# Turning keys, values and outputs by DMA in a two-layer DeltaNet and GLA trunk, with the output projection one step later

## What was changed

Keys, values, GLA keys and gated outputs are turned by 18 DMA transposes a step, issued from SP in one order; TB goes and its bank becomes a third rotating bank. The output projection of a chunk moves one step later, into the places of the Z and ZG projections, and these move to its old places. The norm's gain is multiplied into the rows of the output weights once a layer, by DVE. TT, vp and wT lose their second buffer. Weights arrive laid out by slab, with 16 KB in one piece for each partition.

```diff
-    out = 1 <= it <= NU
+    out = 2 <= it <= NU + 1
 ...
-    use("Z", a2)
+    use("OP0", out)
     use("CV0", a1)
     use("PJ2", a1)
     use("CV1", a1)
-    use("ZG", a2)
+    use("OP1", out)
     use("PJ3", a1)
     use("CV2", a1 and even)
-    use("OP0", out)
+    use("Z", a2)
     use("CV3", a1 and even)
-    use("OP1", out)
+    use("ZG", a2)
 ...
-        A = [ps("A0"), ps("A1")]
+        A = [ps("A0"), ps("A1"), ps("A2")]
-        TB = ps("TB")
 ...
+            def turn(out, in_, sem):
+                e.dma_start(out=out, in_=in_, transpose=True).then_inc(S[sem], 16)
+            def turn_k(c):
+                e.wait_ge(*a_read("CV1", 2 * (c // 2) - 2))
+                if c:
+                    e.wait_ge(S["kvp_ready"], c)
+                for h in range(4):
+                    turn(kt[:, h, :], kT[:, (c // 2) % 2, h, chunk_sl(c)], "kt_in")
+            def turn_v(c):
+                e.wait_ge(*a_read("CV1", 2 * (c // 2) - 1))
+                for h in range(4):
+                    turn(vt[:, h, :], vT[:, (c // 2) % 2, h, chunk_sl(c)], "vt_in")
+            def turn_kh(c):
+                e.wait_ge(*a_read("PJ3", 2 * (c // 2) - 1))
+                if c:
+                    e.wait_ge(S["kv_filled"], ktok_count(c) - 1)
+                for pr in range(2):
+                    turn(ktok[:, pr * 128:(pr + 1) * 128], kh[:, (c // 2) % 2, pr, chunk_sl(c)], "ktok_in")
+            def turn_o(c):
+                e.wait_ge(S["ogD_ready"], c + 1)
+                e.wait_ge(S["ogG_ready"], c + 1)
+                if c:
+                    e.wait_ge(*a_filled("OP1", c + 1))
+                for h in range(8):
+                    turn(oT[:, h, :], og[:, h, :], "oT_in")
+            for it in range(-1, LAST + 1):
+                n, r, q = it, it - 1, it - 2
+                if n + 1 < NU:
+                    turn_k(n + 1)
+                if 0 <= r + 1 < NU and (r + 1) % NCH < NCH - 1:
+                    turn_kh(r + 1)
+                if 0 <= r < NU:
 ...
+                    e.dma_start(out=xr[:, r % 2, :], in_=src[...]).then_inc(S["xr_in%d" % (r % 2)], 16)
+                if n + 1 < NU:
+                    turn_v(n + 1)
+                if 0 <= r < NU:
+                    turn_o(r)
+                if 0 <= q < NU:
 ...
+                    e.wait_ge(S["ln_done"], q + 1)
+                    e.dma_start(out=dst[...], in_=xr[:, q % 2, :]).then_inc(S["stored%d" % (q % 2)], 16)
 ...
-                e.dma_start(out=w_slab(l, s), in_=src).then_inc(w_in[(NSLAB * l + s) % NSLOT], 16)
+                e.dma_start(out=w_slab(l, s), in_=w_d[l, s]).then_inc(w_in[(NSLAB * l + s) % NSLOT], 16)
 ...
         def pe_prog(e):
-                    for h in range(4):
-                        e.transpose(tb[:, h * 128:(h + 1) * 128], kT[:, nb, h, ns], ident_bf[:])
-                    for h in range(4):
-                        ins = e.transpose(tb[:, 512 + h * 128:512 + (h + 1) * 128], vT[:, nb, h, ns], ident_bf[:])
 ...
-                    for pr in range(2):
-                        ins = e.transpose(tb[:, pr * 128:(pr + 1) * 128], kh[:, rb, pr, rsl], ident_bf[:])
 ...
-                    for h in range(8):
-                        ins = e.transpose(tb[:, h * 128:(h + 1) * 128], og[:, h, :], ident_bf[:])
 ...
         def act_prog(e):
-                    act(oT[:, 0:4, :], tb[:, 0:4, :], AF.Copy, scale=gain[:, 0, l:l + 1]).then_inc(S["oTd_ready"], 1)
-                    act(oT[:, 4:8, :], tb[:, 4:8, :], AF.Copy, scale=gain[:, 1, l:l + 1]).then_inc(S["oT_ready"], 1)
 ...
                     e.wait_ge(S["ot_ready"], r + 1)
+                    if r:
+                        e.wait_ge(S["oT_in"], 16 * 8 * r)
                     for h in range(4):
                         ins = act(og[:, h, :], ot[:, h, :], AF.Square, accum_out=ssq[:, h:h + 1])
 ...
         def dve_prog(e):
+            def scale_wo(l):
+                for half in range(2):
+                    for g in range(2):
+                        ws = w_slab(l, WO0_ + half)[:, 4 * g:4 * g + 4, :]
+                        ins = e.tensor_scalar(out=ws, in0=ws, scalar1=gain[:, g, l:l + 1], scalar2=None, op0=ALU.mult)
+                    ins.then_inc(S["wo_ready"], 1)
 ...
-                    tt(kG[:], h4(tb[:, 0:512]), col4(Ec[:, 0:4]), ALU.mult)
+                    e.wait_ge(S["kt_in"], 64 * (n + 1))
+                    e.wait_ge(S["vt_in"], 64 * (n + 1))
+                    tt(kG[:], kt[:], col4(Ec[:, 0:4]), ALU.mult)
```

More of the change, by code:

```diff
@@ L95, in build @@
     x_d = din("x", [T, D])
-    w_in_d = din("w_in", [DEPTH, D, D_IN])
+    w_d = din("w_slabs", [DEPTH, NSLAB, 128, KC, 512])
+    w8_d = din("w8_t", [128, DEPTH, KC, 24])
     conv_d = din("conv_wt", [128, DEPTH, 12, 4])
@@ L143, in build @@
         Ms = LL[0:64]
-        TT = sb("TT", [128, 2, 4, 128], BF16)
+        TT = sb("TT", [128, 4, 128], BF16)
         kG = sb("kG", [128, 4, 128], BF16)
         kdec = sb("kdec", [128, 2, 4, 128], BF16)
-        vp = sb("vp", [128, 2, 4, 128], BF16)
+        vp = sb("vp", [128, 4, 128], BF16)
         attn = sb("attn", [128, 2, 4, 128], BF16)
-        wT = sb("wT", [128, 2, 4, 128], BF16)
+        wT = sb("wT", [128, 4, 128], BF16)
         zb = sb("zb", [128, 4, 128], BF16)
@@ L158, in build @@
         ktok = sb("ktok", [128, 256], BF16)
+        kt = sb("kt", [128, 4, 128], BF16)
+        vt = sb("vt", [128, 4, 128], BF16)
         R32 = sb("R32", [128, 2, 128])
@@ L231, in a_bank, with x_turned, ktok_count @@
         def a_bank(name, it):
-            return A[A_USE[name, it] % 2]
+            return A[A_USE[name, it] % 3]
         def a_filled(name, it):
             k = A_USE[name, it]
-            return S["a%d_filled" % (k % 2)], k // 2 + 1
+            return S["a%d_filled" % (k % 3)], k // 3 + 1
         def a_read(name, it):
             k = A_USE[name, it]
-            return S["a%d_read" % (k % 2)], k // 2 + 1
+            return S["a%d_read" % (k % 3)], k // 3 + 1
         def a_sem(name, it, what):
-            return S["a%d_%s" % (A_USE[name, it] % 2, what)]
+            return S["a%d_%s" % (A_USE[name, it] % 3, what)]
+        def x_turned(x):
+            return a_read("XT", x - 4)
+        def ktok_count(r):
+            return r - r // NCH + 1
         def w_slab(l, s):
@@ L261, in sp_prog @@
             e.wait_ge(*w_loaded(0, GQK_))
[L262 to L282, removed]
@@ new lines, in load_ln @@
+            def load_ln(l):
+                if l:
+                    e.wait_ge(S["ln_done"], NCH * l)
+                e.dma_start(out=lng[:], in_=lng_d[l].partition_broadcast(128)).then_inc(S["ln_in"], 16)
+                e.dma_start(out=lnb[:], in_=lnb_d[l].partition_broadcast(128)).then_inc(S["ln_in"], 16)
+            for it in range(-1, LAST + 1):
[5 more added lines that the diff above has]
+                if 0 <= r < NU:
+                    src = x_d if layer(r) == 0 else x1_d
+                    c = r % NCH
+                    if r >= 2:
+                        e.wait_ge(S["stored%d" % (r % 2)], 16 * (r // 2))
+                    if layer(r):
+                        e.wait_ge(S["stored%d" % (r % 2)], 16 * ((r - NCH) // 2 + 1))
+                    e.dma_start(out=xr[:, r % 2, :], in_=src[c * 128:(c + 1) * 128, :]).then_inc(S["xr_in%d" % (r % 2)], 16)
+                if n + 1 < NU:
[3 more added lines that the diff above has]
+                if 0 <= q < NU:
+                    dst = x1_d if layer(q) == 0 else y_d
+                    c = q % NCH
+                    e.wait_ge(S["ln_done"], q + 1)
+                    e.dma_start(out=dst[c * 128:(c + 1) * 128, :], in_=xr[:, q % 2, :]).then_inc(S["stored%d" % (q % 2)], 16)
+                for l in layers:
+                    if it == (NCH * l + 1 if l else 0):
+                        load_ln(l)
@@ L344, in pool_prog @@
             load_x(3)
[L345 to L349, removed]
+            e.dma_start(out=w8[:], in_=w8_d).then_inc(S["w8_in"], 16)
+            e.dma_start(out=w2[:], in_=w2_d).then_inc(S["w2_in"], 16)
             load_w(0, GQK_)
@@ L418, in pool_prog @@
                     scaled_params()
+                if it == 16:
+                    e.wait_ge(*a_filled("Z", 15))
+                    load_w(1, WO0_)
+                    e.wait_ge(*a_filled("ZG", 15))
+                    load_w(1, WO1_)
                 if it == -3:
@@ L500, in pool_prog @@
                     e.tensor_copy(out=elast[:, b % 3], in_=src).then_inc(S["elast_ready"], 1)
+                if 0 <= it - 2 < NU:
+                    e.wait_ge(S["mv_ready"], it - 1)
+                    e.tensor_scalar(out=ve, in0=mv[:, 1:2], scalar1=EPS, scalar2=None, op0=ALU.add).then_inc(S["ve_ready"], 1)
+                    e.wait_ge(S["ve_ready"], it - 1)
+                    tt(rstd, ve, mhalf[:, 0:1], ALU.pow).then_inc(S["rstd_ready"], 1)
                 if 0 <= it + 2 < NU:
@@ L509, in pool_prog @@
                     tt(sqs[:, 1], qc, qc, ALU.mult).then_inc(S["sq_ready"], 1)
```

(171 more changed lines are left out.)

53 lines of the change are left out of this document (11 added, 42 removed).

## What the kernel has to compute

```python
def hybrid_layer(x, w_in, conv_w, ..., dn_norm_g, gla_norm_g, w_out, ln_g, ln_b):
    proj = einsum("btd,de->bte", x, w_in)
    dn_q, dn_k, dn_v, dn_z, dn_b, dn_a, g_q, g_k, g_v, g_z, g_r = _split(proj, IN_SIZES)
    q, k, v = silu(causal_short_conv(concat(dn_q, dn_k, dn_v), conv_w))   # q, k L2-normalised
    o_dn = gated_delta_rule_chunked(q, k, v, g, beta)
    o_dn = head_rms_norm(o_dn, dn_norm_g) * silu(dn_z)
    o_gla = gla_chunked(g_q, g_k, g_v, log_f)
    o_gla = head_rms_norm(o_gla, gla_norm_g) * silu(g_z)
    y = einsum("bte,ed->btd", concat(o_dn, o_gla), w_out)
    return layer_norm(DEEPNORM_ALPHA * x + y, ln_g, ln_b)
```

## The kernel as it stood

| | before |
|---|---|
| time, median of 3 runs | 1232.81 us |
| the profiled execution: time, span of its slowest core | 1231.72 us, 1230.2 us |
| spans of the 8 cores | 1212.3 to 1230.2 us |
| TensorE busy | 1111.0 us (90%) |
| DVE, ScalarE, GpSimd busy | 682.2 (55%), 668.0 (54%), 557.7 us (45%) |
| TensorE's share of the chain that ended last | 60% |
| DMA queues, share of 16 engines | software 16.8%, hardware 8.1% |

### Its profile

The page is one execution under the profiler, slowest core; times in us unless marked ns, Lnnn a source line. Parts: engine busy times, 40 slices in busy tenths (PEclk is TensorE's granted clock), DMA queues, the critical chain, the costliest instruction groups (busy, mean ns, idle before and its releaser), DMA issues.

```text
span 1230.2 us, 50392 instructions; the slowest of 8 cores (1212.3 to 1230.2 us)
## 1 busy us (share of the span) xinstructions
PE 1111.0 (90%) x19824; PEld 814.6 (66%) x19824; DVE 682.2 (55%) x1546; ACT 668.0 (54%) x1909; POOL 557.7 (45%) x875
## 2 busy tenths in 40 slices
PE   3679999999999999988989999999999999999873
PEld 2567676767777776666757777677777767676441
DVE  0124555566665646655555655646666565656554
ACT  1336555556655565555545655566465655555542
POOL 9534354445544444543535544454545345444222
PEclk9789999999999999989989999999999999999886
DMA  9996011111011111167154121111111011111100
GB/s 123 153 167 89 11 45 46 39 44 46 11 46 45 45 46 40 43 79 113 45 89 95 25 67 45 45 45 45 38 35 39 19 37 37 36 37 37 37 37 35
DMA packets 38292, 66.32 MB, mean 54 GB/s; under 512 B 6800, under 2 KB 25264, under 8 KB 38064
## 3 DMA queue, kind: packets, MB, share of 16 engines
q0 software_dynamic: 27552, 27.38, 16.8%
q1 hardware_dynamic: 10512, 35.72, 8.1%
HBM read 73.69 MB, written 16.78 MB: 74 GB/s over the span
## 4 chain that ended last, share of the span: by engine, by line
PE 60%; DVE 13%; issue 11%; ACT 10%; POOL 3%; DMA 2%; DVEq 0%; ACTq 0%; POOLq 0%
PE A L518 39%; PE I L518 12%; DMA w<-w_in 2%; PE P L518 2%; DVE V L1025 2%; DVE og L1028 2%; PE RO L518 2%; ACT L866 2%; ACT og L866 1%; PE A L853 1%; ACT ET L866 1%; DVE gB L1135 1%; PE TB L812 1%; DVE S L1028 1%; PE RA L518 1%
## 5 line engine op out<-in xcount | busy, mean ns | idle before, releaser
L518 PE MATMUL A<-xT,w 128*128 128x256 bf16 (+1 forms) x2176 | 278.8, 277 | 20.6 <-DMA w<-w_in 12.2
L518 PEld LDWEIGHTS A<-xT,w 128*128 128x128 bf16 (+1 forms) x2176 | 201.0, 99 | 58.0 <-issue 29.6
L518 PE MATMUL A<-w,xT 128*128 128x512 bf16 (+1 forms) x1024 | 197.6, 331 | 5.1 <-POOL w L336 3.7
L288 POOL TENSOR_TENSOR dgw<-ident,convw 128x1024 fp32r<-128x1024 f32 x96 | 182.0, 1895 | 0.0
L518 PEld LDWEIGHTS A<-w,xT 128*128 128x128 bf16 x1024 | 80.8, 98 | 80.6 <-issue 11.3
L518 PE MATMUL A<-raw,dgw 128*128 128x256 f32 x768 | 117.4, 296 | 12.6 <-issue 7.3
L518 PE MATMUL A<-w,oT 128*128 128x512 bf16 x512 | 125.3, 389 | 3.4 <-ACT oT L866 2.4
L518 PE MATMUL I<-V 32*32 32x32 f32 (+1 forms) x7168 | 102.3, 203 | 26.0 <-DVE V L1025 14.3
L518 PEld LDWEIGHTS I<-V 32*32 32x32 f32 x7168 | 87.8, 108 | 46.8 <-issue 41.3
L518 PEld LDWEIGHTS A<-raw,dgw 128*128 128x128 f32 x768 | 100.1, 194 | 19.5 <-issue 18.0
L1028 DVE SCALAR_TENSOR_TENSOR xr<-xr,A 128x512 f32<-128x512 f32 x64 | 44.0, 688 | 110.4 <-PE A L518 110.4
(11 more groups left out here) (179 smaller groups left out, 2392.2 us busy)
## 6 DMA issues: line engine op xcount, KB each, us to landing
xr<-x SPq DMA_DIRECT2D x32, 512.0 KB, 3.8
w<-w_in POOLq DMA_DIRECT2D x14, 1024.0 KB, 24.0
xa<-x POOLq DMA_DIRECT2D x32, 256.0 KB, 4.1
x<-xr SPq DMA_DIRECT2D x16, 512.0 KB, 2.8
y<-xr SPq DMA_DIRECT2D x16, 512.0 KB, 2.6
w<-w_out POOLq DMA_DIRECT2D x4, 1024.0 KB, 39.1
lng<-ln_g SPq DMA_DIRECT2D x2, 512.0 KB, 8.6
lnb<-ln_b SPq DMA_DIRECT2D x2, 512.0 KB, 11.1
```

The costliest lines, as they stand in the source:

```text
L288: return e.tensor_tensor(out=out, in0=in0, in1=in1, op=op)
L518: return e.matmul(out, lhsT=lhsT, rhs=rhs, start=start, stop=stop)
```

## A guess before measuring

The prediction took TensorE, busy for 90% of the span, to bound the steady part. It summed 1232.8 - 36 (transposes) - 5 (third bank) - 5 (start) + 8 (end) = 1195 us, said 1192 for fewer semaphores, range 1160 to 1245 us.

## Timing with the edit

Change in run time: +4.7%.

| | before | after |
|---|---|---|
| time, median of 4 runs | 1231.53 us | 1288.42 us |
| ratio | 1 | 1.0473 (95% interval 1.045 to 1.0495) |
| the profiled execution: time, span of its slowest core | 1231.72, 1230.2 us | 1290.48, 1288.9 us |
| TensorE, DVE, ScalarE busy | 1111.0, 682.2, 668.0 us | 1092.0, 748.1, 622.2 us |
| granted clock of the core shown | 0.968 | 0.937 |

kG is the first product that DVE makes of the turned keys, once a chunk; its start is a mark that both traces have, and the steps are measured from one kG to the next. Steps alternate: an odd step, that of an odd chunk, also has the scan of the GLA gates. The changes of the three stretches sum to the 58.7 us between the spans, so all three are longer.

A forecast was written before the change was run, and what follows sets the result against it.

The forecast's parts named there:

- TensorE saves 1.1 us a step, all of it on the path, 36 us.: Steady steps: 18 transposes leave TensorE, saving 1.1 us a step, 36 us over 32 steps, all on the path.
- Weights laid out by slab arrive earlier; 5 us gained at the start.: Start: TensorE idles 12.2 us until a weight slab lands; slabs laid out as read arrive somewhat earlier, gaining 5 us.
- The end gets 8 us longer.: End: the last output goes through DMA before its projection, eight transfers in one queue, adding 8 us.
- A transfer takes the queue less than 1.9 us, so 18 fit in a step.: Steady steps of 35.0 us: the 18 transposes fit if each takes the queue under about 1.9 us, expected through overlap.
- The rival of 1600 us: DMA queue: transposes follow singly at 2.6 us, 47 us a step, some 1600 us; chance of any slower result 0.22.
- The third bank, 5 us: Steady part: a third rotating bank can only take small waits away, counted as 5 us saved.
- fewer semaphores for TensorE, 3 us: TensorE has fewer semaphores to stop at, which lowered the forecast from 1195 to 1192 us.

## Looking back

### Why the prediction was wrong

It forecast 1192 us, faster; the kernel took 1288.42 us, 4.7% slower. The main cause is that the turned data now comes through shared resources, and the step that consumes it waits there for longer than TensorE saves. DVE reads the turned keys and values from SBUF while GpSimd works: holding GpSimd back in odd steps, and nothing else, brought the ratio to before from 1.0473 to 1.0229. And the first transposes stand between large weight packets: weights in pieces of 2 KB instead of 16 KB, and nothing else, brought it to 1.0287. Both together, with the transposes still on DMA, brought it to 1.0048.

- **"TensorE saves 1.1 us a step, all of it on the path, 36 us."** This is the step that failed in the steady part. In even steps it nearly held (36.5 to 35.5 us). Odd steps, which also have the scan of the GLA gates, went from 34.0 to 36.2 us. DVE's three products of the turned keys and values (kG, kdec, vp) used to read a PSUM bank, and ran in 0.68 us each beside GpSimd's work on the convolution weights. Now both their inputs lie in SBUF, and beside the same work vp takes 2.38 us. The gate scan behind it starts 1.9 us later, TensorE waits 1.72 us for a block of the triangular inverse, and then runs for a while at the lower of its two clock levels, 1.2 GHz (granted clock 0.95 over an odd step, 1.00 before). With GpSimd's work held back until DVE had done the scan, odd steps took 33.8 us and the time fell from 1288 to 1260 us. The Trainium skill, "SBUF — State Buffer", section "Who interferes with whom", states the rule: a DVE instruction with two SBUF inputs contends with GpSimd instructions that read SBUF. The trace agrees, and it holds for DVE's product with the identity too (1.16 us, and 4.06 us beside GpSimd). The prediction put this at nothing: it never looked at where DVE's operand would lie. The trace of the kernel before had the price already, in a DVE product that read SBUF there too: the gating of the DeltaNet output (og from ot and zD) took 2.86 us beside GpSimd's work on the weights, and 1.14 us in a step without.
- **All 1.1 us a step.** Even without the collision, only part of it arrived: with GpSimd held back, an odd and an even step took 69.5 us together, against 70.5 us before: 1.0 us less, where the sum has 2.2. That edit makes TensorE wait 1.0 us for the convolution's data in an odd step, which may be most of the rest.
- **"Weights laid out by slab arrive earlier; 5 us gained at the start."** TensorE's wait for the first slab shrank by 0.3 us only (6.61 to 6.29), that for the small gate weights from 5.62 to 3.37 us. But the first chunk's transposes now shared the DMA engines with weight packets, each of which took an engine 0.56 us, and passed nearly one for one with them. DVE waited 32.1 us for the values and began chunk 0 24.8 us later. With the weights in pieces of 2 KB, and nothing else changed, it began at 65.7 us, 2.6 us earlier than in the kernel before. So transposes beside small pieces cost the start nothing; beside large pieces they did. Large pieces without the transposes were not run.
- **"The end gets 8 us longer."** It got 14.0 us longer: eight issues of 1.23 us and a landing of 2.3 us stand on the path twice, for the last chunk and the one before. Starting half of them earlier took 6.5 us of it back. The mechanism was right and counted once instead of twice.
- **"A transfer takes the queue less than 1.9 us, so 18 fit in a step."** Right: 1.23 us each, 22 us a step. The rival of 1600 us, transfers of 2.6 us one after the other, did not come about.
- **The third bank, 5 us, and fewer semaphores for TensorE, 3 us.** Neither was tried by itself, so no run shows these terms.
- About 6 us were lost at the change of layers (chunks 13 to 17 took 162.7 us after 156.5), where TensorE waited 17.0 us for turned outputs. With weights in pieces of 2 KB that wait was 2.6 us, and yet the same chunks took 161.1 us; so the wait alone does not explain it, and the cause stays open.

Even with GpSimd held back, the small pieces and the earlier start at the end, the kernel stands at 0.9981 of before, not at the 0.97 that was forecast: the steady steps give about half of what was counted, the end still has 59.7 us against 52.0, and the change of layers is unexplained.

### What to carry to other kernels

When an operand moves from PSUM to SBUF, ask which engine shares that path and is busy at that moment: here the same instruction took three and a half times as long, and what stood behind it in the same program paid. Look in the trace of before for an instruction that already has both inputs there; it may show the price. When small transfers join a DMA system that still carries bulk loads, look at the bulk's packets: here they set the delay of the small ones, so a layout is to be judged together with what else is on the engines. A serial issuing engine, as SP was here, can be free in the steady state and cost its full sum at the end, where nothing hides it.

### What the runs showed of the hardware that was not expected

- A DMA transpose of 128x128 bf16 from SBUF to SBUF holds the issuing engine for 1.23 us and lands 2.4 us after issue (medians of 256); the largest landing time, 16.4 us, fell at the change of layers, while weights were loading.
- Eight such transposes are 1280 packets; they needed the stretch from 45 to 93 us beside packets of 0.56 us, and were through by 66 us beside packets of 0.12 us, with the engines full in both.
- A DVE product of two bf16 operands, 128x512, took 0.68 us beside GpSimd's dgw with one operand in PSUM, and 2.38 us with both in SBUF. With GpSimd idle the second form took 0.68 us too.
- A wait of 1.72 us in an otherwise full step was followed by a lower granted clock in each of five odd steps (chunks 19 to 27: 0.95); with a wait of 1.0 us at another place instead, the same five showed 1.00.
